# A trunk kernel's first loads: the second chunk of x in three pieces, and ten products of ones at the start

## Chip, cores and metric

The kernel runs on the eight cores of one Trainium2 chip, as one program with different data for each core. The metric is the device time of one execution in microseconds (us), that of the slowest core. Engines are named as the profile names them: PE is TensorE (its weight loads are PEld), ACT is ScalarE, DVE is VectorE, POOL is GpSimd, and SP is the sync engine, which issues most of the transfers (DMA).

## What is computed

One inference step of a decoder layer with two parallel mixers (a pooling mixer and a latent attention) and an MLP, for a prompt of 1040 tokens and for eight running sequences of eight new tokens each. The part that the change touches is the beginning: the input x is normalised and projected to the key/value latents, the rotary key and the query latents.

```python
def rms_norm(x, g):
    xf = x.astype(jnp.float32)
    y = xf * lax.rsqrt(jnp.mean(xf * xf, axis=-1, keepdims=True) + EPS)
    return (y * g.astype(jnp.float32)).astype(x.dtype)
...
xn_p = rms_norm(xp, g_attn)                       # (B, 1040, 1024)
...
proj = xn @ w_in
u_pool, q_lat, c_kv, k_r, gate_logits = jnp.split(proj, IN_SPLITS, axis=-1)
q = rms_norm(q_lat, g_q_lat) @ w_uq
c_kv = rms_norm(c_kv, g_kv_lat)
k_r = apply_rope(k_r, cos, sin)
```

Everything later (the keys, both attentions, the pooling, the gates, the output projection and the MLP) builds on these. All of it is float32.

## The kernel before

Each core has two blocks of 64 prompt tokens and one running sequence of its own, and works out the latents of all prompt tokens again for itself. Its input `xT` holds x turned, 128 features by chunk: eight chunks `k` of 128 partitions by 1104 columns (`XCOLS`). The columns are tiles of tokens: 0 is the core's own blocks, 1 a small one with the new tokens and the meta tokens, 2 to 8 the other prompt tokens. `SOON` (336) is the column at which tile 2 ends, `MID` (720) the one at which tile 5 ends. `w_lat` holds the 672 columns of `w_in` for the latents, also by chunk: 288 for keys and values (`KVR`) and 384 for queries.

The front of the program is a loop over the eight chunks that runs on several engines at once.

- SP asks for the transfers, in the order in which its code stands (lines 363 to 372): chunk 0's x in three pieces, cut at `SOON` and `MID`, with the first 288 columns of its weights after the first piece, and then for each further chunk the whole of x (552 KB) and the whole of `w_raw` (336 KB). All go through one queue. `x_raw` has four buffers (`XBUF`), so from chunk 4 on SP first waits until chunk `k - 4` has been used (lines 369, 370). ACT issues two small transfers in a queue of its own: the gains `cols` and the query columns of chunk 0's weights (line 1100).
- ACT (lines 1104 to 1116) copies each piece of x, times the gain, to `xh` in the rounded format that PE multiplies at a single pass, copies the weights to `wh`, and squares x for the norm (`sq_sum`, `x_sq`).
- DVE (lines 1454 to 1469) makes `xg` (x times the gain for the core's own columns), `xl`, the rest that the rounding left of x, and `wl`, the rest of the weights. The list `parts` (line 301) says which pieces there are, and the functions `part_in` and `through` (lines 302, 303) which semaphore a piece's data bring and how many steps stand finished after chunk `k`.
- PE (line 708 on) works through chunk `k` as follows: `query_latents` (line 553: three products of full float32), `own_latents` (lines 546, 547: two), and then for the tiles 1 to 8 `latents` (line 540: `wh` by `xh`, `wl` by `xh`, `wh` by `xl`), 24 products in all. Ahead of tile 1 it waits for `wh`, `wl` and `xl`. In chunk 0, where x comes in pieces, it waits for `xl` once more ahead of the tiles 3 and 6 (line 730).

The sums of all eight chunks stay in the eight banks of PSUM. After the loop PE goes on with the projections, the attention and the MLP, whose weights SP streams through a ring of eight slots, each asked for once PE has used what was in it.

`ones` and `ident` are written by POOL at the start (lines 406, 407), and the semaphore `ident` counts first the one and then the other.

Of the kernel before, what the change touches and what calls it, by code (L numbers as in the profile page):

```python
# [24 lines left out]
P = 128  # L25
D = 1024
KD = D // P
# [38 lines left out]
XCOLS = OTHER_AT + OTHERS  # L66
# [20 lines left out]
WIDE = XCOLS - SM_AT  # L87
WQ = 2 * (KV + HQ)
XBUF = 4


LINE_A, LINE_B, LINE_S = HALO, 2 * HALO + BLOCK, 2 * HALO + 2 * BLOCK + STATE + 1
# [59 lines left out]
def program(nc, A, Y):  # L152
# [3 lines left out]
    ident, ones = keep("ident", [P, P]), keep("ones", [P, P])  # L156
# [35 lines left out]
    w_raw, x_sq = f_r("w_raw", [P, KD, LAT]), f_r("x_sq", [P, 2, XCOLS])  # L192
# [11 lines left out]
    x_r = Region(memory, keep.next)  # L204
    x_raw = x_r("x_raw", [P, XBUF, XCOLS])
    xh, xl = x_r("xh", [P, 2, WIDE], F32R), x_r("xl", [P, 2, WIDE], F32R)
# [46 lines left out]
    ps = nc.alloc_psum_tensor("ps", [P, 8, 512], F32)  # L253
# [3 lines left out]
    front_in = [sem(f"front_in{k}") for k in range(KD)]  # L257
# [20 lines left out]
    S = {k: sem(k) for k in names}  # L278

    def slot(i):  # L280
        return ring[:, i % SLOTS, :]
# [16 lines left out]
    SOON = TILES[2][0] + TILES[2][1]  # L298
    MID = TILES[5][0] + TILES[5][1]

    parts = [(0, 0, SOON), (0, SOON, MID), (0, MID, XCOLS)] + [(k, 0, XCOLS) for k in range(1, KD)]
    through = lambda k: k + 3
    part_in = lambda k, a: (S["late_in" if a == SOON else "last_in"], 16) if a else (front_in[k], 32 if k else 16)
    raw_in = lambda k: (front_in[k], 32) if k else (S["wq_in"], 16)

    found = {name: n + 1 for n, name in enumerate(("vx", "vb", "rx", "ev", "mm", "mv", "ss_bn", "ss0", "v", "rb", "tot", "sd"))}
# [29 lines left out]
    def used(i):  # L336

        if i < T_UKT:
            return S["proj"], i + 1
        if i < T_UV:  # L340
            return S["qt_p"], 1
        if i < T_O:
            return S["uv"], H
        if i < T_FF:
            return S["o"], i - T_O + 1
        f = next(f for f in range(NF) if i in (w1_tile(f), w2_tile(f)))
        return (S["w1"] if i == w1_tile(f) else S["w2"]), f + 1
# [11 lines left out]
    with nc.Block() as block:  # L359

        @block.sync
        def _(sp):
            sp.dma_start(x_raw[:, 0, 0:SOON], A["xT"][:, 0, 0:SOON]).then_inc(front_in[0], 16)
            sp.dma_start(w_raw[:, 0, 0:KVR], A["w_lat"][:, 0, 0:KVR]).then_inc(S["wq_in"], 16)
            sp.dma_start(x_raw[:, 0, SOON:MID], A["xT"][:, 0, SOON:MID]).then_inc(S["late_in"], 16)
            sp.dma_start(x_raw[:, 0, MID:XCOLS], A["xT"][:, 0, MID:XCOLS]).then_inc(S["last_in"], 16)
            for k in range(1, KD):
                if k >= XBUF:
                    sp.wait_ge(S["sq"], through(k - XBUF))
                    sp.wait_ge(S["xl"], through(k - XBUF))  # L370
                sp.dma_start(x_raw[:, k % XBUF, :], A["xT"][:, k, :]).then_inc(front_in[k], 16)
                sp.dma_start(w_raw[:, k, :], A["w_lat"][:, k, :]).then_inc(front_in[k], 16)
            sp.dma_start(wq[:], A["w_uk"]).then_inc(S["wq_in"], 16)
            for i in range(NSTREAM):
                if i < XBUF:

                    sp.wait_ge(S["sq"], through(KD - XBUF + i))
                    sp.wait_ge(S["xl"], through(KD - XBUF + i))
                elif i == XBUF:
                    sp.wait_ge(S["lat_p"], NT - 1)  # L380
                elif i == SLOTS:
                    sp.dma_start(w_uq[:], A["w_uq"]).then_inc(S["uq_in"], 16)
                elif i == SLOTS + 2:
                    sp.dma_start(wpm[:], A["w_pool_map"]).then_inc(S["wpm_in"], 16)
                if i >= SLOTS:
                    sp.wait_ge(*used(i - SLOTS))
                sp.dma_start(slot(i), A["stream"][i]).then_inc(ring_in[i % SLOTS], 16)
                if i == T_UKT + 1:

                    sp.wait_ge(S["proj"], T_UKT)  # L390
                    sp.dma_start(kT[QK:ROWS, :, :], A["key_rows"]).then_inc(S["mask_in"], 16)
                    sp.dma_start(qT[QK:ROWS, :, 0:NEW_AT], A["query_rows"]).then_inc(S["mask_in"], 16)
                    sp.wait_ge(S["po"], KD)
                    sp.dma_start(tri_raw[:], A["tri"]).then_inc(S["mask_in"], 16)
                    sp.wait_ge(S["gp"], 1)
                    sp.dma_start(x_own[:], A["xT"][:, :, OWN_AT:OWN_AT + TOK]).then_inc(S["xo_in"], 16)
            for a in range(0, KD, 3):
                b = min(a + 3, KD)
                sp.wait_ge(S["y"], b)
                sp.dma_start(Y["yT"][:, a:b], y_out[:, a:b]).then_inc(S["y_stored"], 16)  # L400
            sp.wait_ge(S["y_stored"], 16 * 3)
            sp.wait_ge(S["stored"], 16 * 4)
# [132 lines left out]
        def _(pe):  # L535
            def latents(i, k):
                at, bank = TILES[i][0], lat_bank(i)
                keys = slice(at - SM_AT, at - SM_AT + P)
                for n, (x, w) in enumerate(((xh, wh), (xh, wl), (xl, wh))):
                    last = nc.tensor.matmul(ps[:, bank, 0:KVR], x[:, k % 2, keys], w[:, k, :], start=k == 0 and n == 0 and bank in (0, 1, 4),  # L540
                                            stop=k == KD - 1 and n == 2, skip_group_check=True)
                return last

            def own_latents(k):
                own = xg[:, k, OWN_AT:OWN_AT + P]
                nc.tensor.matmul(ps[:, 2, SIDE:SIDE + P], own, w_raw[:, k, 0:P], start=k == 0, stop=k == KD - 1, skip_group_check=True)
                return nc.tensor.matmul(ps[:, 6, SIDE:SIDE + KVR - P], own, w_raw[:, k, P:KVR], start=k == 0, stop=k == KD - 1,
                                        skip_group_check=True)

            def query_latents(k):  # L550

                for c in range(NQ):
                    last = nc.tensor.matmul(ps[:, 3 + 2 * c, SIDE:SIDE + TOK], w_raw[:, k, KVR + c * P:KVR + (c + 1) * P],
                                            xg[:, k, OWN_AT:UCOLS], start=k == 0, stop=k == KD - 1, skip_group_check=True)
                return last
# [9 lines left out]
            def squares(i):  # L565

                at = TILES[i][0]
                nc.tensor.matmul(ps[:, 0, SQ_COL + 2 * i:SQ_COL + 2 * i + 2], sq_sum[:, at:at + P], ones[:, 0:2], start=False, stop=True, skip_group_check=True
                                 ).then_inc(S["sq_p"], 1)
# [118 lines left out]
            def s_turn(g):  # L688
# [14 lines left out]
                else:  # L703
                    pe.wait_ge(*copied(len(turns) - 4))
                nc.tensor.transpose(ps[:, 2, 0:P], kr_past[:, GT * g:GT * (g + 1), :].rearrange("p t d -> p (t d)"), ident[:]
                                    ).then_inc(S["s_krt"], 1)

            for k in range(KD):
                if k == 0:
                    pe.wait_ge(S["w0_in"], 16)  # L710
                else:
                    pe.wait_ge(*raw_in(k))
                pe.wait_ge(S["xo"], k + 1)
                query_latents(k)
                if k == 0:
                    pe.wait_ge(*raw_in(k))
                own_latents(k)
                pe.wait_ge(S["wh"], k + 1)
                pe.wait_ge(S["wl"], k + 1)
                for i in range(1, NT):  # L720
                    if k == KD - 1 and i == 4:
                        pe.wait_ge(S["sq_sum"], KD - 1)
                        pe.wait_ge(S["ident"], 2)
                        for n in range(NT):
                            squares(n)
                        nc.tensor.matmul(ps[:, 0, SIDE:SIDE + UCOLS], ones[:], sq_sum[:, 0:UCOLS], start=False, stop=True, skip_group_check=True
                                         ).then_inc(S["ssb"], 1)
                    if i == 1:
                        pe.wait_ge(S["xl"], 1 if k == 0 else through(k))
                    if i in (3, 6) and k == 0:  # L730
                        pe.wait_ge(S["xl"], i // 3 + 1)
                    last = latents(i, k)
                    if k == KD - 1:
                        last.then_inc(S["lat_p"], 1)
                    elif i == NT - 1:
                        last.then_inc(S["x_used"], 1)
# [214 lines left out]
            for hd in range(H):  # L951
# [5 lines left out]
                for rc in range(2):  # L957
                    last = nc.tensor.matmul(ps[:, 3 + hd % 2, 0:TOK], slot(T_UV + rc)[:, hd * P:(hd + 1) * P], ctxT[:, rc, hd, :],
                                            start=rc == 0, stop=rc == 1)
# [3 lines left out]
            for j in range(KD):  # L963
# [3 lines left out]
                for k in range(KD):  # L967
                    if j == 0:
                        pe.wait_ge(S["merged"], k + 1)
                    last = nc.tensor.matmul(ps[:, 5 + j % 2, 0:TOK], slot(T_O + j)[:, k * P:(k + 1) * P], merged[:, k, :],  # L970
                                            start=k == 0, stop=k == KD - 1)
# [838 lines left out]
```

## Time and profile before

| | |
|---|---|
| Time, median of 3 runs | 388.62 us (388.58 to 388.70) |
| Profiled execution, its own time | 388.59 us |
| Span of the profile, slowest core | 386.7 us (all cores 386.4 to 386.7) |
| Mean granted clock of TensorE, all cores | 0.999 to 1.000 |
| PE busy | 376.9 us (97% of the span), 2953 instructions |
| DVE, ACT, POOL busy | 165.0, 130.5, 42.1 us |
| Chain of work that ended last | PE 94%, DMA 2%, DVE 2%, SP's queue 1% |
| Transfers | 66.55 MB, on the average 172 GB/s |

The span runs from the first to the last instruction of the slowest core, and the time is 1.9 us longer, by what lies around the program. Busy time is what an engine's instructions take; PE's instructions overlap, and their ends are modelled, so the distance from one start to the next tells more of its pace than the length of one. The granted clock is what a throttle leaves of TensorE's speed. The profile shows core 6.

### The profile page before, as it was taken

The numbers are of one execution on the slowest core, as the hardware profiler recorded it, in microseconds if no ns is written. First come the engines' busy times: TensorE is split into PE (matmuls) and PEld (weight loads), VectorE is DVE, ScalarE is ACT, GpSimd is POOL, SyncE is SP. The second block draws the span as 40 slices with busy tenths as digits, with TensorE's granted clock in tenths as the row PEclk, the third lists the DMA queues.
The fourth block names the chain that finished last, engine by engine and source line by source line (L and its number), as shares of the span: only waits on it lengthen the run. The fifth ranks groups of instructions, "written<-read, shape, count | busy, mean of one in ns | idle before, by whom it ended". The sixth has DMA issues, their size and how long they took to land.

```text
span 386.7 us, 7293 instructions; the slowest of 8 cores (386.4 to 386.7 us)
## 1 busy us (share of the span) xinstructions
PE 376.9 (97%) x2953; PEld 358.5 (93%) x2953; DVE 165.0 (43%) x404; ACT 130.5 (34%) x290; POOL 42.1 (11%) x78
## 2 busy tenths in 40 slices
PE   4999999999999999999999999999999999999996
PEld 4999999888999999999988987899999999999996
DVE  2577686278454866666455551633000000000002
ACT  4656314257767665553532330112000000000000
POOL 1040125224615000100000000000000000000000
PEclk9999999999999999999999999999999999999999
DMA  7997399986442940000000000299899999999841
GB/s 184 324 261 254 96 273 328 312 300 197 118 108 51 254 156 2 0 2 3 1 2 0 2 0 2 62 288 281 243 281 282 292 293 271 293 276 288 283 162 59
DMA packets 20423, 66.55 MB, mean 172 GB/s; under 512 B 2516, under 2 KB 4740, under 8 KB 20260
## 3 DMA queue, kind: packets, MB, share of 16 engines
q1 hardware_dynamic: 18342, 60.42, 50.8%
q0 software_dynamic: 1760, 5.45, 5.6%
q8 instruction: 24, 0.39, 0.4%
q10 hardware_dynamic: 288, 0.21, 0.2%
q14 instruction: 9, 0.07, 0.1%
HBM read 65.25 MB, written 0.82 MB: 171 GB/s over the span
## 4 chain that ended last, share of the span: by engine, by line
PE 94%; DMA 2%; DVE 2%; SPq 1%; ACT 0%; issue 0%; DVEq 0%; ACTq 0%
PE ps L988 15%; PE ps L997 15%; PE ps L657 10%; PE ps L779 7%; PE ps L780 6%; PE ps L540 6%; PE ps L858 6%; PE ps L970 4%; PE ps L604 3%; PE ps L637 2%; DMA w_raw<-in_w_lat 2%; PE ps L806 2%; PE ps L699 2%; PE ps L897 2%; PE ps L865 2%; PE ps L618 2%
## 5 line engine op out<-in xcount | busy, mean ns | idle before, releaser
L988 PE MATMUL ps<-hg,ring 128*128 128x136 f32 x512 | 64.4, 279 | 0.0
L997 PE MATMUL ps<-z,ring 128*128 128x136 f32 x512 | 64.2, 279 | 0.0
L988 PEld LDWEIGHTS ps<-hg,ring 128*128 128x128 f32 x512 | 61.6, 190 | 0.0
L997 PEld LDWEIGHTS ps<-z,ring 128*128 128x128 f32 x512 | 61.5, 190 | 0.0
L1663 DVE SCALAR_TENSOR_TENSOR z<-ps,rstd_h 128x136 f32<-128x136 f32 x32 | 9.5, 299 | 100.3 <-PE ps L988 100.3
L1270 ACT ACTIVATE z<-z 128x136 f32<-128x136 f32 x32 | 10.0, 316 | 102.7 <-PE ps L997 101.3
L657 PE MATMUL ps<-xg,ring 128*128 128x136 f32 (+1 forms) x320 | 42.4, 286 | 0.2 <-DVE gate_a L1422 0.2
L657 PEld LDWEIGHTS ps<-xg,ring 128*128 128x128 f32 x320 | 40.2, 190 | 2.3 <-issue 1.6
L1231 ACT ACTIVATE s_sq<-ps 128x512 f32<-128x512 f32 x32 | 19.1, 597 | 25.7 <-PE ps L780 25.7
L779 PE MATMUL ps<-wqh,s_ch 128*128 128x320 f32 x64 | 22.1, 346 | 0.0
L1580 DVE TENSOR_REDUCE s_ss<-s_sq 128x8 f32<-128x512 f32 x32 | 21.6, 675 | 0.0
L540 PE MATMUL ps<-wh,xh 128*128 128x288 f32 x64 | 20.5, 320 | 0.7 <-DVE wl L1467 0.7
L858 PE MATMUL ps<-c_keys,pT 128*128 128x258 f32 x80 | 20.4, 387 | 0.0
L779 PE MATMUL ps<-wqh,s_cl 128*128 128x320 f32 x64 | 20.1, 313 | 0.0
L779 PE MATMUL ps<-wql,s_ch 128*128 128x320 f32 x64 | 19.9, 312 | 0.0
L540 PE MATMUL ps<-wl,xh 128*128 128x288 f32 x64 | 19.4, 303 | 0.0
L540 PE MATMUL ps<-wh,xl 128*128 128x288 f32 x64 | 19.2, 300 | 0.0
L780 PE MATMUL ps<-wql,s_ch 128*128 128x256 f32 x64 | 18.0, 281 | 0.0
L780 PE MATMUL ps<-wqh,s_cl 128*128 128x256 f32 x64 | 18.0, 281 | 0.0
L780 PE MATMUL ps<-wqh,s_ch 128*128 128x256 f32 x64 | 18.0, 281 | 0.0
L1576 DVE TENSOR_TENSOR s_sum<-ps,s_rope 128x64 f32<-128x64 f32 x32 | 7.2, 224 | 22.0 <-ACT s_sq L1231 17.1
L1395 DVE TENSOR_REDUCE st<-hsq 128x8 f32<-128x768 f32 (+2 forms) x9 | 10.1, 1127 | 14.7 <-ACT hsq L1053 13.0
(262 smaller groups left out, 681.8 us busy)
## 6 DMA issues: line engine op xcount, KB each, us to landing
ring<-in_stream SPq DMA_DIRECT2D x95, 512.0 KB, 6.2
x_raw<-in_xT SPq DMA_DIRECT2D x7, 552.0 KB, 8.5
w_raw<-in_w_lat SPq DMA_DIRECT2D x7, 336.0 KB, 9.7
w_uq<-in_w_uq SPq DMA_DIRECT2D x1, 1152.0 KB, 13.5
x_own<-in_xT SPq DMA_DIRECT2D x1, 544.0 KB, 6.5
wq<-in_w_uk SPq DMA_DIRECT2D x1, 512.0 KB, 13.5
wpm<-in_w_pool_map SPq DMA_DIRECT2D x1, 512.0 KB
out_yT<-y_out SPq DMA_DIRECT2D x2, 204.0 KB, 2.2
```

Of the source, the lines that this page charges most:

```text
L540: last = nc.tensor.matmul(ps[:, bank, 0:KVR], x[:, k % 2, keys], w[:, k, :], start=k == 0 and n == 0 and bank in (0, 1, 4), stop=k == KD - ...
L604: last = nc.tensor.matmul(ps[:, 6, :].rearrange("p (a n) -> p a n", a=2), c[:, p % 2, rc, :], halves(w, rc), start=rc == 0 and n == 0, sto ...
L657: last = nc.tensor.matmul(ps[:, project_bank(n), SIDE:SIDE + hi - lo], slot(n)[:, k * P:(k + 1) * P], xg[:, k, lo:hi], start=k == 0, stop= ...
L779: nc.tensor.matmul(ps[:, bank, 0:KV + HQ], keys, w[:, rc, 0:KV + HQ], start=first, stop=end)
L780: last = nc.tensor.matmul(ps[:, bank + 1, 0:KV], keys, w[:, rc, KV + HQ:2 * KV + HQ], start=first, stop=end)
L858: nc.tensor.matmul(ps[:, context_bank(hd), 0:AUG], of[:, at:at + P], c_meta[:] if t == META_TILE else c_keys[:, t, 0:AUG], start=t == 0, s ...
L970: last = nc.tensor.matmul(ps[:, 5 + j % 2, 0:TOK], slot(T_O + j)[:, k * P:(k + 1) * P], merged[:, k, :], start=k == 0, stop=k == KD - 1)
L988: last = nc.tensor.matmul(ps[:, 3 + f % 3, 0:TOK], slot(w1_tile(f))[:, k * P:(k + 1) * P], hg[:, k, :], start=k == 0, stop=k == KD - 1)
L997: last = nc.tensor.matmul(ps[:, j // 3, (j % 3) * TOK:(j % 3 + 1) * TOK], slot(w2_tile(f))[:, j * P:(j + 1) * P], z2[:, f % 2, :], start=f ...
L1231: nc.scalar.activation(s_sq[:, t % 2, :].rearrange("p (a n) -> p a n", a=2), ps[:, 3 + 2 * (t % 2):5 + 2 * (t % 2), 0:KV], ACT.Square).the ...
L1395: nc.vector.tensor_reduce(st[0:r, p, 0, a:2 * H], hsq[0:r, a * QK:2 * H * QK].rearrange("p (h d) -> p h d", d=QK), AX.X, ALU.add).then_inc ...
L1580: nc.vector.tensor_reduce(s_ss[:, H * t:H * (t + 1)], s_sq[:, t % 2, :].rearrange("p (h d) -> p h d", d=NOPE), AX.X, ALU.add).then_inc(S[" ...
```

## The change

It does two things. Chunk 1's x now comes in three pieces, cut like chunk 0's: the first piece is asked for together with chunk 1's weights as before, the second once chunk 0's second piece has landed, and the third once chunk 0's third has. Only then does SP go on to chunk 2. ACT and DVE handle chunk 1 by pieces accordingly, and PE waits for `xl` ahead of the tiles 1, 3 and 6 in chunk 1 too. And ahead of its loop PE multiplies `ones` by `ones` ten times into bank 7, which nothing has been written to by then. The result is never read.

```diff
+WARM = 10
...
-    parts = [(0, 0, SOON), (0, SOON, MID), (0, MID, XCOLS)] + [(k, 0, XCOLS) for k in range(1, KD)]
-    through = lambda k: k + 3
-    part_in = lambda k, a: (S["late_in" if a == SOON else "last_in"], 16) if a else (front_in[k], 32 if k else 16)
+    parts = [(k, a, b) for k in range(2) for a, b in ((0, SOON), (SOON, MID), (MID, XCOLS))] + [(k, 0, XCOLS) for k in range(2, KD)]
+    through = lambda k: k + 5 if k else 3
+    part_in = lambda k, a: (S["late_in" if a == SOON else "last_in"], 16 * (k + 1)) if a else (front_in[k], 32 if k else 16)
...
             sp.dma_start(x_raw[:, 0, MID:XCOLS], A["xT"][:, 0, MID:XCOLS]).then_inc(S["last_in"], 16)
-            for k in range(1, KD):
+
+            sp.dma_start(x_raw[:, 1, 0:SOON], A["xT"][:, 1, 0:SOON]).then_inc(front_in[1], 16)
+            sp.dma_start(w_raw[:, 1, :], A["w_lat"][:, 1, :]).then_inc(front_in[1], 16)
+            sp.wait_ge(S["late_in"], 16)
+            sp.dma_start(x_raw[:, 1, SOON:MID], A["xT"][:, 1, SOON:MID]).then_inc(S["late_in"], 16)
+            sp.wait_ge(S["last_in"], 16)
+            sp.dma_start(x_raw[:, 1, MID:XCOLS], A["xT"][:, 1, MID:XCOLS]).then_inc(S["last_in"], 16)
+            for k in range(2, KD):
...
+            pe.wait_ge(S["ident"], 1)
+            for _ in range(WARM):
+                nc.tensor.matmul(ps[:, 7, 0:P], ones[:], ones[:], start=True, stop=True)
             for k in range(KD):
...
-                    if i == 1:
-                        pe.wait_ge(S["xl"], 1 if k == 0 else through(k))
-                    if i in (3, 6) and k == 0:
-                        pe.wait_ge(S["xl"], i // 3 + 1)
+                    if i in (1, 3, 6) and k < 2:
+                        pe.wait_ge(S["xl"], 3 * k + i // 3 + 1)
+                    elif i == 1:
+                        pe.wait_ge(S["xl"], through(k))
```

SP's requests at the start, before (336 columns are a first piece, 384 a second or third, 1104 a whole chunk of x; 288 and 672 are columns of weights):

```order
L363 DMA x_raw<-in_xT 128x336
L364 DMA w_raw<-in_w_lat 128x288
L365 DMA x_raw<-in_xT 128x384
L366 DMA x_raw<-in_xT 128x384
L371 DMA x_raw<-in_xT 128x1104
L372 DMA w_raw<-in_w_lat 128x672
L371 DMA x_raw<-in_xT 128x1104
L372 DMA w_raw<-in_w_lat 128x672
```

And now:

```order
L364 DMA x_raw<-in_xT 128x336
L365 DMA w_raw<-in_w_lat 128x288
L366 DMA x_raw<-in_xT 128x384
L367 DMA x_raw<-in_xT 128x384
L369 DMA x_raw<-in_xT 128x336
L370 DMA w_raw<-in_w_lat 128x672
L372 DMA x_raw<-in_xT 128x384
L374 DMA x_raw<-in_xT 128x384
L379 DMA x_raw<-in_xT 128x1104
L380 DMA w_raw<-in_w_lat 128x672
```

The first four are the same. Of chunk 1 a third of x and all weights stand in the fifth and sixth place, and the rest of x follows the weights; before each of the rows L372 and L374 SP waits for a landing, and everything from L379 on stands behind both waits.

PE's start, before (one row for equal products in succession):

```order
L553 MATMUL ps<-xg,w_raw 128x136 x3
L546 MATMUL ps<-w_raw,xg 128x128
L547 MATMUL ps<-w_raw,xg 128x160
L540 MATMUL ps<-wh,xh 128x288
L540 MATMUL ps<-wl,xh 128x288
```

And now:

```order
L719 MATMUL ps<-ones 128x128 x10
L561 MATMUL ps<-xg,w_raw 128x136 x3
L554 MATMUL ps<-w_raw,xg 128x128
L555 MATMUL ps<-w_raw,xg 128x160
L548 MATMUL ps<-wh,xh 128x288
L548 MATMUL ps<-wl,xh 128x288
```

The ten products stand ahead of the first weights' wait; what follows is in its old order, with line numbers eight higher.

## Rows read from the trace of the kernel before

**Rows 1.** Waits of PE, core 6: us in total, times, longest

```profile
PE ps L553 <- DMA w_raw<-in_w_lat: 5.3, 1, 5.3
PE ps L540 <- DVE wl L1467: 0.7, 1, 0.7
PE ps L657 <- DVE gate_a L1422: 0.2, 1, 0.2
...
```

**Rows 2.** Chain that ended last, core 6, first 60 us: start us, us, what

```profile
...
3.10 8.20 DMA w_raw<-in_w_lat
...
11.33 1.09 ACT xh L1109
...
12.45 1.20 DVE xl L1463
...
14.12 3.39 PE ps L540 x24
...
18.70 3.17 PE ps L540 x24
...
```

**Rows 3.** Order of time, core 6, first 22 us: start us, us, instruction

```profile
...
0.75 0.20 POOL L406 MEMSET ones<- 128x128 f32 x1 [0.29 <-POOLq L1783]
0.75 0.40 SPq L363 DMA_DIRECT2D x_raw<-in_xT  x1
...
4.05 1.48 SPq L372 DMA_DIRECT2D w_raw<-in_w_lat  x1
...
5.28 1.73 PE L553 MATMUL ps<-xg,w_raw 128*128 128x136 f32 x6 [5.28 <-DMA w_raw<-in_w_lat]
...
7.26 0.61 ACT L1109 ACTIVATE xh<-x_raw,cols 128x384 fp32r<-128x384 f32 x1 [1.69 <-DMA x_raw<-in_xT]
...
7.78 0.51 ACT L1116 ACTIVATE sq_sum<-x_raw 128x384 f32<-128x384 f32 x1
7.98 0.62 DVE L1463 SCALAR_TENSOR_TENSOR xl<-x_raw,cols,xh 128x384 fp32r<-128x384 f32 x1 [2.28 <-ACT xh L1109]
...
8.73 0.44 PE L540 MATMUL ps<-wl,xh 128*128 128x288 f32 x1
...
8.90 0.62 DVE L1463 SCALAR_TENSOR_TENSOR xl<-x_raw,cols,xh 128x384 fp32r<-128x384 f32 x1 [0.30 <-ACT xh L1109]
...
10.53 0.29 PE L540 MATMUL ps<-wh,xh 128*128 128x288 f32 x1
...
12.11 0.85 PE L553 MATMUL ps<-xg,w_raw 128*128 128x136 f32 x6
...
17.35 0.86 PE L553 MATMUL ps<-xg,w_raw 128*128 128x136 f32 x6
...
18.43 0.40 PE L540 MATMUL ps<-wh,xh 128*128 128x288 f32 x1
...
```

**Rows 4.** Order of time on core 0, PE: its chunk 2 latents begin

```profile
...
18.50 0.40 PE L540 MATMUL ps<-wh,xh 128*128 128x288 f32 x1
...
```

**Rows 5.** Chain that ended last on core 4, in chunk 0

```profile
...
7.13 0.43 PE ps L546 x2
...
```

**Rows 6.** Stretches, core 6: us, busy by engine, PEclk, DMA share, GB/s

```profile
...
0.75:1.75 1.00, 0.00 (x0) 0.00 (x0) 0.00 (x0) 0.07 (x1) 0.96 (x8) 1.00 0.00 0
4.25:5.25 1.00, 0.00 (x0) 0.00 (x0) 0.27 (x2) 0.49 (x2) 0.00 (x0) 1.00 0.49 46
8.00:10.00 2.00, 2.00 (x10) 2.00 (x10) 1.22 (x2) 1.21 (x3) 0.00 (x0) 1.00 0.99 286
...
```

**Rows 7.** Requests from 4.0 to 4.1 us, core 6, then core 5: KB, us to landing

```profile
...
w_raw<-in_w_lat SPq DMA_DIRECT2D x1, 336.0 KB, 9.7
...
w_raw<-in_w_lat SPq DMA_DIRECT2D x1, 336.0 KB, 10.5
```

**Rows 8.** Order of time on core 4, PE: chunk 1 begins, chunk 2's latents begin

```profile
...
12.61 0.86 PE L553 MATMUL ps<-xg,w_raw 128*128 128x136 f32 x6
...
18.12 0.40 PE L540 MATMUL ps<-wh,xh 128*128 128x288 f32 x1
...
```

## Prediction

> **What bounds the kernel now.** I read the waits of TensorE (PE) first. PE waits 5.3 us for the first weights, 0.7 us once for the low halves of the second chunk's weights, and then never more than 0.2 us to the end of the program [rows 1]. So whatever the front of the program gives back or loses should reach the end whole, unless it opens a new wait. Next I read the chain of waits through the front. It doesn't run over PE's own work in the first chunk. It runs over the second chunk's w_raw (asked for at 3.10, landed 8.20 us later, at 11.30), ScalarE's copy xh (1.09 us for 944 columns), VectorE's rest xl (1.20 us), and then wl, and releases PE at 14.12 [rows 2]. From landing to PE's first product of latents that is 14.12 - 11.30 = 2.82 us, a number that I use again below.
>
> Third, the order of time on the first 19 us of core 6. The first chunk's products run from 5.28 to 12.11. A product of L540 shows 0.44 us at 8.73 and 0.29 us at 10.53, while those of the next chunks take 3.17 us for 24, 0.13 us apart [rows 2, 3]. So TensorE begins at the lower of its two levels (1.2 GHz) and is at 2.4 GHz from about 10.4 us, after some 5 us of products back to back. (The granted clock reads 1.00 in every stretch, the one from 8 to 10 us too [rows 6], so the level has to be read from the products.)
>
> Every core's program ends about 368.2 us after its chunk 2 products of latents begin: 386.7 - 18.43 on core 6 [rows 3]. I therefore forecast that one start, call it T2, and take the latest core's, 18.50 on core 0 [rows 4], as the reference.
>
> **The ten products.** They need the memset of ones, done at 0.75 + 0.20 = 0.95 [rows 3], and nothing else. Each is of the shape of L546, which takes 0.43 us at the low level [rows 5], so ten take 4.3 us and end at about 5.3, when the first weights have landed anyway (5.28 on core 6). On a core whose weights land earlier, chunk 0 starts late by the difference. I price that at nothing, since chunk 0 is held by its second x piece below. If the clock rises as long after PE's first product as it did before (about 5 us), it rises near 6 us instead of 10.4.
>
> **Chunk 0 at the high level.** The first pieces of work (L553, L546, L547) take 1.08 us at that level (17.35 to 18.43 on chunk 2 [rows 3]), at most twice that at the low one, so PE is at tile 1 between 6.4 and 7.5 and through tiles 1 and 2 by 8.3 at the latest. Then it needs xl of piece two: 7.98 + 0.62 = 8.60 [rows 3]. That is **the wait that takes the clock's place**: part of what the clock gives is lost to it. From 8.65 the 18 remaining products take 18 x 0.13 = 2.36, so chunk 1 is reached at 11.0, not at 12.11. Piece three (xl done at 8.90 + 0.62 = 9.52) is in time for tile 6 at 9.8.
>
> **Chunk 1 in pieces.** What PE needs first is now 168 KB of x and 336 KB of w_raw, not 552 + 336: 384 KB fewer ahead of the landing at 11.30. At 286 GB/s (8 to 10 us [rows 6]) they are 1.4 us, so it lands at 9.9. The chain behind it is shorter too, since a piece of 384 columns takes 0.61 and 0.62 us [rows 3] where 944 took 1.09 and 1.20, and this piece is smaller still: below 2.82 - 0.48 - 0.58 = 1.8 us, so wl is there by 11.7. PE comes to its latents at 11.0 + 1.08 = 12.1: no stall, where there was one of 0.7. Piece two's xl ends about 9.9 + 1.35 + 0.61 + 0.12 + 0.62 = 12.6 (1.35 is what ScalarE does for piece one, an estimate from the same rows) and is wanted at 12.9. Piece three's is 1.12 later (one more copy of 0.61 and square of 0.51 [rows 3]), 13.7, and is wanted at 14.1. So chunk 1 runs from 12.1 to 15.3, and PE alone would set T2 at 15.3 + 1.08 = 16.4.
>
> **Chunk 2 comes no earlier.** Its x and w are now asked for after SP has seen chunk 0's last piece land (no later than about 8.2, since its xl starts at 8.90 behind 0.61 us of xh [rows 3]), not ahead of the request for w_raw at 4.05. But they stand behind the same bytes in the queue, which has some 330 KB left when that piece lands (an estimate: the requests made by then, less what rates like those of [rows 6] have moved). So I take the landing of w_raw as it was: on core 6 at 4.05 + 9.7 = 13.75, on core 5, asked for in the same tenth of a us, 10.5 later, at 14.55 [rows 3, 7]. Its one x piece is as large as before, so 2.82 us follow: T2 = 16.6 on core 6, 17.4 on core 5. **The second chunk's gain is thus cut by the third chunk's landing.** Chunk 3's 888 KB take some 3 us at these rates, while PE takes 4.4 us a chunk, so it isn't waited for.
>
> **The sum.** The latest T2 goes from 18.50 to 17.4: -1.1 us. Beyond it PE has no wait that shows, and the streams behind are released by PE's own steps, so all of it reaches the end. The extra ACT and DVE instructions (four and two pieces more) lie beside PE. The profiled execution took 388.59 us, which is 0.03 under the median: 388.59 - 1.1 = **387.5 us**. Ends: all cores on PE's path, -2.0 us (386.6); the chunk 2 landing 0.3 us later through a short gap in the queue, -0.8 us (387.8).
>
> **Rivals.** (B) *A gap in the queue.* SP waits twice, and its requests take 1.0 us from issue to the first bytes (x asked for at 0.75, nothing moved before 1.75 [rows 3, 6]). If the queue runs dry for 0.4 to 1.0 us, T2 is 17.8 to 18.4 and the time 387.9 to 388.5, say 388.2. For it: what is left in the queue at 8.0 lasts about as long as a request takes. Against it: SP's first wait ends with chunk 0's second piece at 7.3 [rows 3], so chunk 1's second piece joins the queue before.
> (C) *The ten products don't raise the clock, or too late.* The pieces alone then help only the cores that waited. On core 4 PE came to chunk 1 only at 12.61, so its latents can't begin before 12.61 + 1.08 = 13.7, and T2 at 13.7 + 3.23 + 1.08 = 18.0 instead of 18.12 [rows 8] (3.23 from 14.12 to 17.35 [rows 2, 3]): 388.59 - 0.5 = 388.1. Against it: the products are of the same kind as the ones that preceded the rise. The reverse, a clock without pieces, would give the cores that waited for w_raw (T2 18.43 on core 6) nothing at all.
> (D) *The slow second of loading goes.* From 4.25 to 5.25 only 46 GB/s arrive, against 286 later [rows 6], while SP has four to eight requests out. If fewer requests in the queue shorten this, all landings move up by as much as 1 us and PE's path too: T2 15.4 to 16.5, 385.5 to 386.6. Against it: up to 4 us the same requests are out in both kernels.
> (E) *Slower: the queue restarts as at the program's begin.* If the queue empties before chunk 2's requests arrive and starts up again with a request's 1.0 us and a stretch like that at 46 GB/s, the landing is 2 us later or more, 16.6, T2 = 19.4, 0.9 later than now: 389.5. It decides from a landing of 18.50 - 2.82 = 15.7, 1.2 us later than core 5's. Against it: the rows show pieces asked for in a row overlapping: xl of chunk 0's second and third piece start 0.92 us apart [rows 3].
>
> The Trainium skill speaks against cutting transfers: "DMA: Bandwidth & Descriptors", under Anatomy of one DMA, fits a fixed part of about 2.0 us to each, and its section on measured bandwidth wants copies of 1 MiB or more. If the two added requests each paid that in turn, chunk 2 would land 4 us later and, by this estimate from the page, the time would be 388.59 + 2.9 = 391.5. The 0.92 us of [rows 3] speak against paying it in turn.
>
> **How the numbers follow.** My forecast 0.66, with 386.6 to 387.8 as its own range; B 0.12, C 0.08, D 0.08, E 0.06. A measurement here tells 0.2%, 0.8 us, from no change: below 387.8 is faster. Forecast and D are faster (0.74), B and C lie within (0.20), E is slower (0.06). The range takes in the forecast's ends, B and C: 386.5 to 388.4; D, E and the outermost of B are left out.
>
> **What would show it.** Right: PE's products of ones from about 1 to 5.3 us; the pairs of L546 in chunk 0 (or at the latest tile 3) at the high level; a new wait of PE for xl of chunk 0's second piece, near 8.6; chunk 1 without a wait for wl, begun near 12.1; T2 near 16.5 to 17.4, on some cores after a wait for chunk 2's wl. Wrong: a stretch with idle DMA between 8 and 10 us; w_raw of chunk 2 landing later than 14.6; chunk 0's L540 still 0.44 us long after 8.6; or a new PE wait after 20 us that gives the gain back.

## The result, and the profile after

The changed kernel is slower, by 0.6%. Its best run takes 390.14 us and the profiled one 391.94 us, where the kernel before, run beside it, takes 388.66 us (388.58 to 388.74). The ratio is 1.0058, with a 95% interval of 1.0035 to 1.0082. The forecast was 387.5 us, and 386.5 to 388.4 as its range. In four of the changed kernel's six runs (411.5 to 443.4 us), in many runs of the experiments and in one of the kernel before, two or more cores ran at a mean granted clock near 0.92 or lower; such runs are left out of every comparison of times, and such cores wherever spans are given, so that a time that rests on few runs comes with the spans of the cores at 0.985 or above, the counted cores.

The cores of the profiled run, with span and mean granted clock:

```profile
core 0: 385.3 us, clock 1.000
core 1: 390.1 us, clock 0.991
...
core 5: 387.0 us, clock 0.999
core 6: 388.2 us, clock 0.994
core 7: 385.8 us, clock 1.000
```

Before, all cores lay within 0.3 us of each other. Now 4.8 us lie between them, two have become faster than any core before, and the two slowest are those whose granted clock isn't whole. I read core 6, which the rows ahead of the prediction show too. PE's waits on it (us in total, times, longest), against [rows 1]:

```profile
PE ps L719 <- POOL ones L414: 1.0, 1, 1.0
PE ps L561 <- DVE xg L1469: 0.9, 1, 0.9
PE ps L548 <- DVE wl L1479: 0.9, 1, 0.9
PE ps L548 <- DVE xl L1475: 0.5, 1, 0.5
...
PE ps L561 <- DMA w_raw<-in_w_lat: 0.2, 1, 0.2
```

The wait of 5.3 us for the first weights is filled with products of ones. A wait for wl still shows, of 0.9 us where it was 0.7, and there is a second one of 0.9 for xg. The order of time on PE says where they stand (start, us, instruction; L719 are the ones, L561 stands for L553 of before, L548 for L540):

```profile
1.01 4.33 PE L719 MATMUL ps<-ones 128*128 128x128 f32 x20 [1.01 <-POOL ones L414]
5.49 0.96 PE L561 MATMUL ps<-xg,w_raw 128*128 128x136 f32 x6 [0.15 <-DMA w_raw<-in_w_lat]
...
6.92 0.30 PE L548 MATMUL ps<-wl,xh 128*128 128x288 f32 x1
...
8.23 0.40 PE L548 MATMUL ps<-wh,xh 128*128 128x288 f32 x1 [0.49 <-DVE xl L1475]
...
10.71 0.86 PE L561 MATMUL ps<-xg,w_raw 128*128 128x136 f32 x6
...
11.79 0.40 PE L548 MATMUL ps<-wh,xh 128*128 128x288 f32 x1
...
16.11 0.93 PE L561 MATMUL ps<-xg,w_raw 128*128 128x136 f32 x6 [0.90 <-DVE xg L1469]
...
18.44 0.48 PE L548 MATMUL ps<-wh,xh 128*128 128x288 f32 x1 [0.90 <-DVE wl L1479]
18.72 0.44 PE L548 MATMUL ps<-wl,xh 128*128 128x288 f32 x1
18.96 0.44 PE L548 MATMUL ps<-wh,xl 128*128 128x288 f32 x1
...
22.03 0.29 PE L548 MATMUL ps<-wh,xh 128*128 128x288 f32 x1
```

Down to 11.79 this is the forecast: the ones end at 5.3, chunk 0's latents are 0.13 us apart from 6.92, the wait for xl ends at 8.23, chunk 1's latents begin at 11.79 without a wait and end at 15.2. At 11.79 PE is ahead of [rows 3] by 2.3 us. Then chunk 2 isn't there. T2 is 18.44 on core 6, what it was before (18.43), and from 18.72 to 21.84 the products stand 0.24 us apart: TensorE has gone back to 1.2 GHz.

**Where the data were.** The chain of waits on core 6 (start, us, what), against [rows 2]:

```profile
2.16 5.37 DMA x_raw<-in_xT
...
7.55 0.33 SPq L374
...
7.92 0.43 SPq L379
...
8.40 7.23 DMA w_raw<-in_w_lat
...
15.65 1.09 ACT xh L1121
...
16.77 1.20 DVE xl L1475
...
18.44 4.94 PE ps L548 x24
```

It is a chain that wasn't there before: chunk 0's third piece of x lands at 7.53, SP is released by it, asks for three more transfers, and the third, chunk 2's w_raw, lands 7.23 us later at 15.6. Before, it was asked for at 4.05 and landed at 13.75 [rows 3, 7]. From landing to T2 it is 2.8 us as before. The stretches of core 6 after, and behind them the same ones before (the last two columns are DMA share and GB/s):

```profile
9.00:10.00 1.00, 1.00 (x10) 1.00 (x9) 0.60 (x3) 0.68 (x2) 0.00 (x0) 1.00 1.01 169
10.00:11.00 1.00, 1.00 (x10) 1.00 (x9) 0.59 (x2) 1.00 (x4) 0.00 (x0) 1.00 1.18 133
11.00:12.00 1.00, 1.00 (x10) 1.00 (x10) 0.62 (x1) 0.39 (x1) 0.00 (x0) 1.00 0.55 162
```

```profile
9.00:10.00 1.00, 1.00 (x6) 1.00 (x6) 0.52 (x1) 0.21 (x1) 0.00 (x0) 1.00 1.06 311
10.00:11.00 1.00, 1.00 (x8) 1.00 (x8) 0.00 (x0) 0.00 (x0) 0.00 (x0) 1.00 0.91 286
11.00:12.00 1.00, 1.00 (x10) 1.00 (x9) 0.31 (x1) 0.67 (x1) 0.00 (x0) 1.00 0.99 336
```

In three microseconds 464 KB arrive instead of 933; the 469 that are missing are 1.6 us at 300 GB/s, and the landing is 1.9 us later. The slow stretch can't be seen in the DMA share, which is 1.01 and 1.18 in its first two microseconds: the 16 engines were busy, with packets that took longer, and the rate must be read in bytes. On core 1 the w_raw landed at 16.67, on cores 2 to 5 between 15.5 and 16.0, on core 7 at 14.99. Core 0, which had 280 to 337 GB/s in the same stretch behind the same two waits, has its landing at 14.53, a T2 of 17.34 and a span of 385.3.

**Where the clock was.** Core 1, the slowest, by stretches (the third column from the end is the granted clock):

```profile
15.00:18.00 3.00, 1.18 (x10) 0.98 (x9) 0.50 (x2) 1.30 (x2) 0.00 (x0) 1.00 0.98 304
18.00:20.00 2.00, 1.09 (x7) 0.88 (x6) 2.00 (x3) 2.00 (x3) 0.00 (x0) 0.63 1.01 314
20.00:22.00 2.00, 2.00 (x10) 2.00 (x9) 2.00 (x4) 1.65 (x3) 0.00 (x0) 0.50 1.00 357
22.00:25.00 3.00, 3.00 (x14) 3.00 (x14) 1.74 (x3) 0.00 (x0) 2.93 (x6) 0.50 1.03 317
```

PE waits 1.8 us for xg, works for 1.4, waits 0.9 for wl, and then has half its clock until about 25.4 us. The sum closes: T2 + 368.2 is 19.48 + 368.2 = 387.7 on core 1, its chunk 2 takes 6.98 us where the other cores take 4.32, so 387.7 + 2.7 = 390.4 (390.1 measured). Core 6: 18.44 + 368.2 + 1.5 = 388.1 (388.2). Cores 0 and 7: 17.34 and 17.80, plus 368.2, are 385.5 and 386.0 (385.3 and 385.8).

### The profile page after: what moved, and what is told of

The parts are those of the page before. It is cut to its first block, busy times and chain, and to the rows that moved or that the text cites. A ratio compares the mean times of both kernels' runs of the same rounds, so it can differ in the third digit from the quotient of the medians.

```text
span 390.1 us, 7343 instructions; the slowest of 8 cores (385.3 to 390.1 us)
## 1 busy us (share of the span) xinstructions
PE 382.0 (98%) x2973; PEld 363.0 (93%) x2973; DVE 165.5 (42%) x406; ACT 131.3 (34%) x294; POOL 42.1 (11%) x78
## 4 chain that ended last, share of the span: by engine, by line
PE 93%; DMA 3%; DVE 2%; SPq 1%; ACT 0%; issue 0%; DVEq 0%; ACTq 0%
PE ps L1000 15%; PE ps L1009 15%; PE ps L665 10%; PE ps L791 7%; PE ps L792 6%; PE ps L548 6%; PE ps L870 6%; PE ps L982 4%; PE ps L612 3%; PE ps L645 2%; DMA w_raw<-in_w_lat 2%; PE ps L818 2%; PE ps L707 2%; PE ps L909 2%; PE ps L877 1%; PE ps L626 1%
## 5 line engine op out<-in xcount | busy, mean ns | idle before, releaser
L548 PE MATMUL ps<-wh,xh 128*128 128x288 f32 x64 | 21.1, 330 | 1.1 <-DVE wl L1479 0.9
L548 PE MATMUL ps<-wl,xh 128*128 128x288 f32 x64 | 20.0, 313 | 0.0
L548 PE MATMUL ps<-wh,xl 128*128 128x288 f32 x64 | 19.9, 311 | 0.0
```

## The experiments

Theory: SP's two waits make the queue run slow, that makes chunk 2 late, and the late data let the clock fall. Rivals: the smaller pieces cost rate by themselves; the ten products cost something; chunk 2 is merely asked for too late; the clock falls for a reason of its own.

### The parts, one at a time

**Without SP's waits** (pieces and products stay; the two later pieces count on semaphores of their own):

```diff
-            sp.wait_ge(S["late_in"], 16)
-            sp.dma_start(x_raw[:, 1, SOON:MID], ...).then_inc(S["late_in"], 16)
-            sp.wait_ge(S["last_in"], 16)
-            sp.dma_start(x_raw[:, 1, MID:XCOLS], ...).then_inc(S["last_in"], 16)
+            sp.dma_start(x_raw[:, 1, SOON:MID], ...).then_inc(S["xo_in"], 16)
+            sp.dma_start(x_raw[:, 1, MID:XCOLS], ...).then_inc(S["wpm_in"], 16)
```

> The change without SP's two waits: chunk 1's second and third piece are asked for at once, each with a semaphore of its own; the ten products stay. Theory (the waits let the queue run low, chunk 2 lands 2 us late, PE idles, and on some cores its clock falls): the loading rate from 9 to 11.5 us stays above 250 GB/s, w_raw of chunk 2 lands at 13.8 to 14.6, PE's waits ahead of chunk 2 sum to under 1.2 us, T2 is 16.5 to 17.4 and the time 387.5. Rival 1 (smaller pieces cost the rate, whoever waits): it lands after 15 us, T2 over 18, 388.6 or more. Rival 2 (the ten products bring the clock down later, not the idling): the granted clock shows 0.50 in a stretch after 10 us on some core though PE doesn't idle, 389 or more.

Measured: 387.23 us in the one run that counts (before on this chip 388.43 to 388.98 in 22 runs); 30 counted cores of 384.7 to 385.4 us, where 176 of before have 385.9 to 387.1. Chunk 2's w_raw lands at 13.7 to 14.5, as the prediction took it, and T2 is 16.5 to 17.1 on the counted cores. From 9 to 12 us all eight cores have 265 to 345 GB/s. So neither pieces nor products cost rate: the waits do, by themselves or because chunk 2 is asked for later (its w_raw at 5.3 to 5.9 us here, at 8.1 to 8.9 in the change).

**The pieces and waits, without the ten products** (`WARM = 0`).

> The change without the ten products; the pieces and SP's waits stay. Theory: the loading rate falls from 9 to 11.5 us as with the change and chunk 2 lands at 15 to 16.5, but PE comes to chunk 2 about 1.3 us later, so its first wait there is nearly gone and it idles about 1.3 us once; T2 17.8 to 19, 388 to 389, and a clock at 0.50 on few cores or none. Rival 1: the same landing. Rival 2 (products): no clock at 0.50 anywhere.

Measured: 389.52 us, ratio 1.0032 (1.0017 to 1.0047). The w_raw lands at 14.3 to 16.7, so the late landing doesn't need the products; T2 is 17.7 to 19.5, and the time over the 388 to 389 expected. 3 of 78 counted cores show a granted clock below 0.998, called a fallen clock from here on.

**The ten products alone, added to the kernel before:**

```diff
+            pe.wait_ge(S["ident"], 1)
+            for _ in range(WARM):
+                nc.tensor.matmul(ps[:, 7, 0:P], ones[:], ones[:], start=True, stop=True)
             for k in range(KD):
```

> The kernel before with the ten products alone. Theory: chunk 1's w_raw lands at 11.0 to 11.4 as before and releases the latents at 13.8 to 14.2; PE idles some 1.5 to 2 us in two parts where it idled 0.7, and gains nothing: T2 18.1 to 18.5 and 388.6, or more where the clock falls in those two parts, as it did behind the like idle parts of the change. Rival 2 (products bring the clock down by themselves): 0.50 also on cores that don't idle.

Measured: 388.52 us in the one run that counts; 38 counted cores of 386.1 to 387.1, T2 17.86 to 18.54. An earlier clock alone is given back in waits for chunk 1 (0.9 for wl, up to 0.8 for xg), and no counted core has a fallen clock behind them.

**The pieces alone, with neither waits nor products** (e1 with `WARM = 0`).

> Pieces without SP's waits and without the ten products. Theory: chunk 1 doesn't wait for wl, but PE comes to it only at 11.8 to 12.6 in the lower clock; T2 17.5 to 18.0 by core, 388.1, no clock at 0.50 after 11 us. Rival 1 (pieces cost the rate): w_raw of chunk 2 after 15 us, T2 18 or later, 388.6 or more.

Measured: 388.15, 388.70 and 388.15 us, ratio 0.999 (0.9977 to 1.0004). T2 16.8 to 18.0 on the counted cores. Against the 388.70 us of before on this chip the products alone are worth 0.2 us and the pieces alone 0.55 at most, neither clear of noise, and the two together, without the waits, 1.5.

### Which wait, and how much is asked for ahead of it

The chip of these four runs showed on all cores, for the kernel before too, a mean granted clock of 0.96 to 0.98, and in the traces stretches of 0.81 that begin between 13 and 24 us; before took 397.60 us there. Comparisons stay within it.

**The waits alone, in the kernel before** (chunk 1 whole, no products):

```diff
             for k in range(1, KD):
+                if k == 2:
+                    sp.wait_ge(S["late_in"], 16)
+                    sp.wait_ge(S["last_in"], 16)
```

> The kernel before with SP waiting for chunk 0's second and third piece ahead of chunk 2's requests; chunk 1 whole, no products of ones. Theory (what matters is how much the queue holds when SP's wait ends): it holds the whole of chunk 1, some 530 KB instead of 330, longer than a request needs, so the rate from 9 to 11.5 us stays above 230 GB/s, chunk 2's w_raw lands at 13.8 to 15, PE isn't held and the time is 388.6, the same. If the waiting by itself costs (whatever the queue holds), it lands after 15.3 us, PE waits for chunk 2, and the time is 389 or more.

Measured: 398.28 us, ratio 1.001 (0.9989 to 1.0032). Rates of 127 to 209 GB/s from 10 to 11 us on four of the eight cores (314 to 371 on the others), w_raw landing between 13.6 and 16.7. The time is the same, as expected, but the rate and the latest landings are not: with the whole of chunk 1 asked for ahead of the waits the queue still ran slow. So pieces aren't needed for the slow stretch, though it doesn't meet every core.

**All pieces asked for at once, both waits ahead of chunk 2** (the order of e1, with the two `sp.wait_ge` behind the third piece).

> The change with chunk 1's pieces asked for at once and both of SP's waits moved behind them, ahead of chunk 2; the ten products stay. Theory (content of the queue): as without any wait, rate above 230 GB/s from 9 to 11.5 us, chunk 2's w_raw at 13.8 to 15, T2 16.5 to 17.8, 387.3 to 387.9. If the waiting itself costs: landing after 15.3, T2 over 18.1, 389 or more.

Measured: 399.49 us, ratio 1.0029 (1.0006 to 1.0053); w_raw lands between 13.7 and 15.4, and rates dip to 106 to 243 GB/s on three cores from 10 to 12 us, against the expectation. With more bytes ahead of the waits the landing is less late, and not as without waits.

**Products of ones in PE's two waits for chunk 2**, six and six of 88 columns:

```diff
+                if k == 2:
+                    idle_products(KEEP[0])
...
+                if k == 2:
+                    idle_products(KEEP[1])
                 pe.wait_ge(S["wh"], k + 1)
```

> The change with six small products of ones (88 columns, into columns that nothing uses) ahead of PE's first wait for chunk 2 and six ahead of its second, some 0.9 us each, so that PE idles less there. Theory (the clock falls because PE idles for chunk 2): chunk 2 lands as late as with the change, T2 is 17.4 to 19.5, but no core shows 0.50 after 15 us, every core's span is T2 + 368.2 to within 0.2, and the slowest is 388.7 to 389.6. Rival (the clock falls whatever PE does, once it was raised early): 0.50 on one to three cores as with the change, 390 to 392.

Measured: 401.57 us, ratio 1.008 (1.0054 to 1.0106). T2 is 19.5 to 20.2: twelve products take longer than the waits, and the chip's clock was not whole. Inconclusive.

**Without SP's waits, again.**

> The first experiment's kernel again, for more runs: T2 16.5 to 17.4 and 387.2 to 387.5; no change against the first.

Measured: 398.69 us, ratio 1.0011 (0.9989 to 1.0032), a miss, though w_raw lands at 13.9 to 14.5 and T2 is 16.9 to 17.3. An earlier start brought nothing on this chip. Its granted clock from 13 to 16 us is below 1.00 on all eight cores (0.93 on core 0), where e5, without products, still has 1.00; that this took the gain back is likely and not shown.

### On a third chip, with whole clocks

**The change again, unaltered.**

> The change itself, beside the three kernels sent with it, on another chip. If its loss belongs to the kernel and not to the one chip: chunk 2's w_raw lands on several cores later than 15.2 us, TensorE waits twice there, and the time is 0.3 to 0.8% above before. If the loss was that chip's, it is 387.5 to 388.7.

Measured: 388.93 us in the one run that counts (before 388.57 to 389.93 in 11 runs), 0.06% above the median of before and not the 0.3 to 0.8% expected. 2 of 30 counted cores have a clock below 0.998 (388.1 and 388.7 us); the other 28 take 385.1 to 387.6. w_raw lands at 14.5 to 16.6. The late landing belongs to the kernel; most of the loss at the end depends on whether a clock falls in the run.

**Without SP's waits, a third time.**

> SP's two waits taken out again. On a chip whose clock is whole: w_raw of chunk 2 lands near 14 us, chunk 2's latents begin at 16.5 to 17.4, and the time is 387.0 to 387.7, 0.2 to 0.4% below before. If the pieces or the products cost something of their own, it is 388.4 or more.

Measured: no run counts, but 28 cores do, all between 384.6 and 385.5 us, none with a fallen clock; the kernel before has 385.9 to 387.0 beside it, and one core of 388.0 with a fallen clock. w_raw lands at 13.8 to 14.5. With the 1.9 us that lie around the span, 385.5 makes 387.4, as expected. Core 6 in the microseconds in question:

```profile
9.00:10.00 1.00, 1.00 (x9) 1.00 (x9) 0.62 (x1) 0.33 (x1) 0.00 (x0) 1.00 0.84 261
10.00:11.00 1.00, 1.00 (x10) 1.00 (x9) 0.73 (x3) 0.91 (x3) 0.00 (x0) 1.00 1.08 338
11.00:12.00 1.00, 1.00 (x11) 1.00 (x10) 0.51 (x2) 1.00 (x3) 0.00 (x0) 1.00 1.01 300
```

**Only SP's first wait left** (the third piece of chunk 1 counts on `wpm_in`, without a wait ahead of it):

```diff
-            sp.wait_ge(S["last_in"], 16)
-            sp.dma_start(x_raw[:, 1, MID:XCOLS], ...).then_inc(S["last_in"], 16)
+            sp.dma_start(x_raw[:, 1, MID:XCOLS], ...).then_inc(S["wpm_in"], 16)
```

> Only SP's first wait is left; the third piece of chunk 1 and all behind it are asked for about 0.7 us earlier than in the change. If the queue's slow stretch comes from how late chunk 2 is asked for, its w_raw lands about 0.7 us earlier than in the change (15 to 16 us) and the time lies between 387.5 and 389. If any wait that stands in SP's row brings the same slow stretch, landings and time are those of the change (15.5 to 16.7 us, 389.5 to 392).

Measured: 389.48 us in the one run that counts; 46 counted cores of 385.2 to 387.6, and 2 with a fallen clock. w_raw is asked for at 8.0 instead of 8.3 (means of eight cores, f1) and lands at 15.3 instead of 15.8; the time is above the 387.5 to 389 expected for it. One wait is enough for most of the late landing.

**Three and four products in the two waits** (`KEEP = (3, 4)`).

> Three and four small products of ones fill most of TensorE's two waits for chunk 2 (0.5 to 0.9 us each), and are meant to end before the data come. If the clock falls because TensorE idles there, no product after 18 us is 0.24 us apart on a core whose clock is otherwise whole, and the time is 0.5 to 2.4 us below that of the change on this chip, near 389.5. If it falls for another reason, the fall stays on one or two cores and the time is as the change's.

Measured: no run counts; of 28 counted cores none has a fallen clock, and they take 385.4 to 387.3.

### Idling and the clock

**A third wait of SP**, so that chunk 2 is asked for later still:

```diff
+            sp.wait_ge(front_in[1], 32)
             for k in range(2, KD):
```

> The change, with SP also waiting for chunk 1's weights before it asks for chunk 2: chunk 2 is asked for about 1.3 us later (9.4 instead of 8.0 us), so TensorE's first wait for it grows from 1 to 2 us to some 2.4 to 3.3 us. If idling brings the clock down, products 0.24 us apart after chunk 2's latents begin appear on most cores (in the change on 7 of 64), and the time is 391.5 to 394. If not, all spans move by the later start alone, 387.5 to 389, and the time is 389.5 to 391.

Measured: 390.43 to 391.83 us in the runs that count, ratio 1.0066 (1.0046 to 1.0086). The clock fell on 11 of 42 counted cores, more than the 7 of 64 in the change and f1, but not on most, and the time stays below the 391.5 to 394 expected for that. The other 31 take 385.6 to 388.4. The expected later landing did not come: chunk 2 is asked for 1.3 us later and w_raw lands at 14.8 to 16.5, as in the change. So the time of the request alone doesn't set the landing; from 10 to 11 us all eight cores now have 56 to 133 GB/s, and the stretch behind it is faster. Core 7 (stretches, the granted clock third from the end):

```profile
15.00:19.00 4.00, 1.43 (x10) 1.22 (x10) 1.65 (x3) 2.43 (x3) 0.00 (x0) 1.00 0.99 270
19.00:21.00 2.00, 1.67 (x8) 1.70 (x9) 1.80 (x4) 1.25 (x2) 0.00 (x0) 0.63 0.96 303
21.00:23.00 2.00, 2.00 (x10) 2.00 (x10) 2.00 (x3) 1.18 (x2) 0.52 (x1) 0.51 1.00 312
```

**The same, with PE's waits filled** (`KEEP = (16, 4)`).

> The same third wait, with sixteen and four small products of ones in TensorE's two waits (0.15 us each, 2.4 and 0.6 us), so chunk 2 comes as late but TensorE hardly idles. If idling brings the clock down, no core falls and the time is 389.5 to 391, 1.5 to 3 us below the kernel with the third wait alone. If lateness of the data or the queue's state does, as many cores fall as there.

Measured: 390.47 to 390.78 us, ratio 1.005 (1.0034 to 1.0065). None of 44 counted cores has a fallen clock. T2 is later than ever, 20.2 to 20.8, because sixteen products take 3.5 us and not 2.4, so that the median is only 0.5 us below g1's; still all cores end within 388.2 to 389.0, T2 + 368.2. Core 6 (start, us, instruction):

```profile
19.42 1.02 PE L726 MATMUL ps<-ones 128*128 128x88 f32 x8
20.23 0.38 PE L550 MATMUL ps<-wh,xh 128*128 128x288 f32 x1
20.44 0.29 PE L550 MATMUL ps<-wl,xh 128*128 128x288 f32 x1
20.58 0.29 PE L550 MATMUL ps<-wh,xl 128*128 128x288 f32 x1
```

From 20.44 the products after the filled wait stand 0.13 us apart, where core 6 of the change has 0.24 for 3 us.

**Three and four products, again.**

> Three and four small products of ones in the two waits, once more on another chip. If idling brings the clock down: no core with a mean granted clock between 0.985 and 0.998 (0 of 28 in the run before, 7 of 64 in the change), spans up to 387.3, and on a chip without other disturbance a time of 388.9 to 389.3, no longer above the change's best. If the 0 of 28 was chance: two to four such cores.

Measured: 389.22 us by the median, ratio 1.0015 (1.0006 to 1.0024); 1 of 92 counted cores with a fallen clock, the others 385.3 to 387.8. In all, the clock fell on 20 of 154 counted cores that idled in the change's two waits (the change, f1, f4, g1) and on 1 of 164 with products in them (f2, g2, g3), with chunk 2 as late or later; in f2 and g3 the first wait was filled in part, and on some cores 0.4 to 1.0 us of it stay. So lateness alone doesn't bring the clock down, and PE's idling has a part in it. It is not all: in the profiled run of the change the cores 3, 4 and 5 wait as long as core 6 (0.8 to 0.9 and 0.9 us) and keep their clock, e3's cores idle up to 0.8 and 0.9 us at chunk 1 without one fall, and the kernel before has a fallen clock on 2 of 398 counted cores of the three chips with whole clocks. What decides where it falls stays open. What is left in g3, 0.15%, is the late landing by itself.

## Why the prediction was wrong

- **The ten products** held: they run from 1.0 to 5.3, and on core 6 a product of latents takes 0.30 us from 6.92 on, where [rows 3] still show 0.44 at 8.73.
- **Chunk 0 at the high level** held: the wait for xl of piece two ended at 8.23 (8.60 forecast), chunk 1 was reached at 10.71 (11.0).
- **Chunk 1 in pieces** held: w_raw landed at 9.3 (9.9), the latents began at 11.79 (12.1) without the wait for wl.
- **Chunk 2 comes no earlier** is the step that failed, at the words "so I take the landing of w_raw as it was". It landed at 14.5 to 16.7 on the eight cores, against 13.75 and 14.55. Without the waits the landing is as forecast (e1, f3: 13.7 to 14.5). I took a queue with some 330 KB left in it to be one that runs at full rate. It held more than that, some 460 KB on core 6 when chunk 0's last piece landed (1622 KB asked for by 7.53 us, less 154 GB/s until then), and didn't keep the rate up: it fell to 133 GB/s on core 6 and to 101 on core 1. The request that SP made right behind its second wait, for chunk 1's last piece of 192 KB at 7.55, took 4.5 us to land.
- **The forecast's allowance for that**, 0.3 us "through a short gap in the queue", was 1.9 on core 6.
- **Rivals B and E** had the place, SP's waits, but not the mechanism: both let the queue run empty, and the "stretch with idle DMA between 8 and 10 us" named as a sign of being wrong didn't come (from 8 to 9 and from 9 to 10 the DMA share is 0.81 to 1.16 on the eight cores). E's numbers, a landing of 16.6 and T2 of 19.4, are those of core 1 (16.67, 19.48), and that they fit so well is in part luck. Its 0.06 rested on pieces that overlap in [rows 3], and those were asked for in a row at the program's begin, not behind a wait: the row doesn't bear on it. The row that did was the stretch at 46 GB/s with four to eight requests out [rows 6], which I used for D and as a size in E, and not as a sign that requests handed in don't mean bytes that move.
- **The sum** took PE's time after T2 as fixed. With chunk 2 late and PE early, PE idles twice, and on some cores the clock goes back to 1.2 GHz (for 3.4 us on core 6 and 6.8 on core 1), at a cost of 1.5 and 2.7 us. Nothing in the prediction had this. It makes the difference between 389 us (f1's run, in which no clock fell; g3) and 390 to 392.

In the Trainium skill, "TensorE: Matmul & The Clock Gate" says under What's actually happening that the default state is throttled and that activity releases it. The runs agree: behind the ten products the throttle was off by 5.5 us on core 6, where L561 takes 0.96 us against 1.73 before [rows 3], and on that core it came back behind two waits of 0.9 us each, 1.4 us of work apart, though not on the cores 3, 4 and 5 with the same waits. The prediction used the first half of that rule alone.

The prediction also gave the estimate of 391.5 us that follows from the fixed part of each transfer in "DMA: Bandwidth & Descriptors" of the Trainium skill, if paid in turn. That section is on transfers issued by GpSimd, and these are SP's. That the time came near the estimate is chance: e1 has the same pieces at 387.23 us.

## What to carry to other kernels

A wait in the row of an engine that issues transfers holds up everything behind it, and the queue may slow down well before it is empty: add no wait between requests that nothing but order needs (here a semaphore of its own for each piece made both waits needless), and read what it does in GB/s by the microsecond. When a stage is made faster, ask what PE will wait for next, and whether it stays busy while it waits; here two waits of 0.9 us cost another 1.5 us in clock on one core, and nothing on others. Two halves that gain nothing alone (an earlier clock, an earlier chunk) can gain together, so try the pair with each added wait taken out.

## What the runs showed that was not expected

- The rate fell to between 56 and 209 GB/s for one to three microseconds, two to four microseconds after SP's first wait, on most cores, with several requests out and, on core 6 of the change, a DMA share of 0.55 to 1.18. Asking 1.3 us later (g1) did not move the landing, asking 0.3 us earlier (f4) moved it by 0.5. Why the rate falls, and why core 0 of the profiled run was spared, stays open.
- TensorE's granted clock reads 1.00 in the stretches before its first rise, though the products of that time run at 1.2 GHz [rows 3, 6]; when it fell back at 18.5 us the same column showed it, at 0.50 (core 1).
- The version without SP's waits is the fastest seen, 387.23 us, and 384.6 to 385.5 us on 58 cores of two chips. On the chip with a granted clock of 0.96 to 0.98 it was no faster than the kernel before, so that it beats it in general is not shown.
